# Half-tile projections of the 64-row tile on two column halves of the TensorE array

**Trace summary.** One profiled execution on the slowest core, in us unless ns is written; L12 is line 12 of the kernel. 1 busy time (PEld: TensorE's weight loads), 2 busy tenths in 40 slices (PEclk: granted clock), 3 DMA queues, 4 the chain that ended last, 5 costly groups with the idle time before them and its releaser, 6 DMA issues.

```text
span 1273.3 us, 24349 instructions; the slowest of 8 cores (1267.4 to 1273.3 us)
## 1 busy us (share of the span) xinstructions
PE 1238.8 (97%) x8268; PEld 712.2 (56%) x8268; DVE 689.0 (54%) x1290; ACT 371.5 (29%) x748; POOL 274.4 (22%) x395
## 2 busy tenths in 40 slices
PE   5899999999999999999999999999999999999997
PEld 2556544666546655665565466555555565565663
DVE  2744433444444456667466566775656665743344
ACT  3311200111202243443144344433433433310112
POOL 1111000100111222333133233332322311311102
PEclk9999999999999999999999999999999999999999
DMA  9166624645578912243888346469413373474462
GB/s 245 36 141 149 131 54 127 136 109 133 106 138 213 252 50 53 76 106 59 216 180 195 68 96 124 73 135 240 106 38 56 82 149 58 96 191 121 92 99 99
DMA packets 50590, 153.76 MB, mean 121 GB/s; under 512 B 6216, under 2 KB 9672, under 8 KB 50312
## 3 DMA queue, kind: packets, MB, share of 16 engines
q0 software_dynamic: 29664, 92.29, 39.9%
q1 hardware_dynamic: 17928, 58.57, 13.1%
q10 hardware_dynamic: 2880, 1.36, 0.5%
HBM read 190.92 MB, written 34.61 MB: 177 GB/s over the span
## 4 chain that ended last, share of the span: by engine, by line
PE 93%; DMA 2%; issue 2%; DVE 2%; ACT 0%; POOL 0%; DVEq 0%; ACTq 0%; POOLq 0%
PE ps L413 49%; PE ps L431 25%; PE ps L454 8%; PE ps L604 5%; PE ps L400 1%; PE ps L611 1%; PE ps L506 1%; DMA gus<-keep 1%; DMA gfms<-gfm 1%; PE ps L448 1%; PE ps L594 1%; PE ps L518 1%; DMA gus<-wgu 1%; PE ps L492 0%; PE ps L556 0%
## 5 line engine op out<-in xcount | busy, mean ns | idle before, releaser
L413 PE MATMUL ps<-hT,gus 128*128 128x384 bf16 (+1 forms) x3520 | 559.4, 316 | 5.6 <-DMA gus<-wgu 2.4
L413 PEld LDWEIGHTS ps<-hT,gus 128*128 128x128 bf16 x3520 | 341.7, 98 | 201.5 <-issue 12.4
L431 PE MATMUL ps<-wds,hid 128*128 128x512 bf16 (+1 forms) x1276 | 286.8, 379 | 1.2 <-DVE xres L1006 1.2
L731 ACT ACTIVATE th<-ps 128x384 f32<-128x384 f32 (+1 forms) x264 | 125.0, 473 | 543.1 <-PE ps L413 533.3
L983 DVE SCALAR_TENSOR_TENSOR th<-th,ps 128x384 f32<-128x384 f32 (+1 forms) x264 | 139.8, 529 | 242.5 <-ACT th L731 241.9
L431 PEld LDWEIGHTS ps<-wds,hid 128*128 128x128 bf16 (+1 forms) x1276 | 123.5, 99 | 142.4 <-issue 4.4
L1316 POOL TENSOR_TENSOR stat<-stat,mhalf 128x1 f32<-128x1 f32 x121 | 81.8, 677 | 469.8 <-DVE stat L939 455.0
L1006 DVE SCALAR_TENSOR_TENSOR xres<-ps,xres 128x512 f32<-128x512 f32 x140 | 96.5, 689 | 155.5 <-PE ps L431 155.5
L992 DVE TENSOR_TENSOR hid<-ps,th 128x384 bf16<-128x384 f32 (+1 forms) x220 | 116.8, 531 | 31.2 <-PE ps L413 18.6
L413 PE MATMUL ps<-wreg,gus 128*128 128x384 bf16 x704 | 118.2, 326 | 3.3 <-DVE wreg L960 3.3
L454 PE MATMUL ps<-wreg,hTm 128*128 128x512 bf16 (+1 forms) x552 | 115.2, 352 | 0.0
(11 more groups left out here) (113 smaller groups left out, 777.1 us busy)
## 6 DMA issues: line engine op xcount, KB each, us to landing
gus<-wgu POOLq DMA_DIRECT2D x70, 512.0 KB, 6.6
wds<-wd POOLq DMA_DIRECT2D x60, 384.0 KB, 7.1
gus<-keep POOLq DMA_DIRECT2D x40, 512.0 KB, 4.9
keep<-gus SPq DMA_DIRECT2D x29, 512.0 KB, 4.9
xres<-xin SPq DMA_DIRECT2D x18, 512.0 KB, 13.0
yout<-xres SPq DMA_DIRECT2D x17, 512.0 KB, 3.4
aside<-xres SPq DMA_DIRECT2D x12, 512.0 KB, 5.7
xres<-aside SPq DMA_DIRECT2D x12, 512.0 KB, 10.3
```

What stands on the lines that cost most here:

```text
L413: i = e.matmul(ps[:, b, 0:w], lhsT=gus[q % 3][:, half + kc * 128: half + (kc + 1) * 128], rhs=hT_cols(st, st + w)[:, kc, :], start=(kc == ...
L431: i = e.matmul(ps[0:cols, b, :], lhsT=hid_cols(c, j * P, j * P + cols), rhs=wds[m][:, c, :], start=(c == 0), stop=(c == HC - 1))
L731: e.activation(out=th[n % 2][:, 0:w], in_=ps[:, RING_NO["g", n] % 3, 0:w], func=AF.Tanh, scale=0.5).then_inc(S["a_th"], 1)
```

**Old kernel.**

- time, median of 3 runs: 1274.74 us (1274.6 to 1277.24)
- profiled execution, span of the slowest core: 1273.3 us
- spans of the 8 cores: 1267.4 to 1273.3 us
- granted TensorE clock, mean of each core: 0.996 to 0.999 of full speed
- TensorE matmul busy: 1238.8 us (97%) in 8268 matmuls
- VectorE busy: 689.0 us (54%)
- ScalarE busy: 371.5 us (29%)
- GpSimd busy: 274.4 us (22%)

**Reference program.**

```python
def _ffn_half(x, g, wg, wu, wd):
    h = _rmsnorm(x, g)
    return x + 0.5 * ((jax.nn.silu(h @ wg) * (h @ wu)) @ wd)

def _out_proj(ya, yg, g_a, g_g, w_out):
    return jnp.concatenate([_rmsnorm(ya, g_a), _rmsnorm(yg, g_g)], axis=-1) @ w_out

# for the prompt rows and for the sample rows:
#   x = _ffn_half(x, ffn1); z = _rmsnorm(x) @ w_in; ya = windowed attention(z); yg = chunked gMLP(z)
#   x = x + _out_proj(ya, yg); x = _ffn_half(x, ffn2); y = _rmsnorm(x)
```

**Patch.** In the second and fifth slots the 64-row tile's two down units (m = 0 and m = 1) of each half become one unit, placed ahead of the other tiles' m = 1 units. In it each of the 11 steps has two matmuls with the same 64 stationary columns: one takes the first 512 weight columns and writes partitions 0 to 63 of the bank, the other takes the second 512 and writes partitions 64 to 127. VectorE adds the two parts of that bank one after the other. The output projection of the 64-row tile is put on the two halves in the same way. Such a phase has 11 down units in place of 12, so what is placed by unit number moves with it.

```diff
@@ -61,6 +61,15 @@
     return GT * SLOTS[s][1] + j
 
 
+def has_last(s):
+    return SLOTS[s][1] == 2
+
+
+def whole_tiles(s):
+
+    return [j for j in slot_tiles(s) if not (has_last(s) and j == GT - 1)]
+
+
 def row_no(s, j):
 
     return GT + j if s == STAGED else tile_no(s, j) % NX
@@ -83,8 +93,13 @@
             if h == 1:
                 d1.append(len(units))
             for m in range(2):
-                for j in slot_tiles(s):
-                    dn[s, h, j, m] = len(dn)
+                if m == 1 and has_last(s):
+                    dn[s, h, GT - 1, 0] = dn[s, h, GT - 1, 1] = n_dn
+                    n_dn += 1
+                    units.append(("dn", s, h, GT - 1, 1))
+                for j in whole_tiles(s):
+                    dn[s, h, j, m] = n_dn
+                    n_dn += 1
                     units.append(("dn", s, h, j, m))
     return units, first, d1, gu, dn
 
@@ -147,10 +162,10 @@
     at = {u: (0, 0, k // 4, k % 4) for k, u in enumerate((14, 17, 20, 23, 28, 32, 36, 40))}
     phases = [(s, h) for s in range(len(SLOTS)) for h in range(2)]
     for (s, h), nxt in zip(phases[:-1], phases[1:]):
-        nd = 2 * len(slot_tiles(s))
+        nd = 2 * len(slot_tiles(s)) - has_last(s)
         start = FIRST[s] + len(slot_segs(s)) * HC if h == 0 else D1[s]
         for k in range(4):
-            at[start + nd // 2 - 1 + 2 * k] = nxt + (0, k)
+            at[start + len(slot_tiles(s)) - 1 + 2 * k] = nxt + (0, k)
             at[start + nd + 6 + 4 * k] = nxt + (1, k)
     return at
 
@@ -414,12 +429,25 @@
                                  rhs=hT_cols(st, st + w)[:, kc, :], start=(kc == 0), stop=(kc == KC - 1))
                 i.then_inc(S["pe_" + kind], 1)
 
+        def down_last(s, h):
+
+            d = DN_NO[s, h, GT - 1, 1]
+            e.wait_ge(S["d_wd1"], 64 * (2 * s + h + 1))
+            b = ring_bank("d", d)
+            for c in range(HC):
+                for m in range(2):
+                    i = e.matmul(ps[64 * m:64 * m + 64, b, :], lhsT=hid_cols(c, TOK - P, TOK - 64), rhs=wds[m][:, c, :],
+                                 start=(c == 0), stop=(c == HC - 1))
+            i.then_inc(S["pe_dn"], 1)
+
         def down(s, h, j, m):
+            if tile_no(s, j) == LAST:
+                down_last(s, h)
+                return
             d = DN_NO[s, h, j, m]
             si, last_si = (sum((k + 1) * P > g[0] for g in slot_segs(s)) - 1 for k in (j, j - 1))
             first = j == slot_tiles(s)[0]
             newseg = first or si != last_si
-            cols = 64 if tile_no(s, j) == LAST else P
             if first:
                 e.wait_ge(S[f"d_wd{m}"], 64 * (2 * s + h + 1))
             b = ring_bank("d", d)
@@ -428,7 +456,7 @@
                     e.wait_ge(S["v_hid"], gu_no(s, h * HC + HC - 2, si) + 1)
                 if m == 0 and newseg and c == HC - 1:
                     e.wait_ge(S["v_hid"], gu_no(s, h * HC + HC - 1, si) + 1)
-                i = e.matmul(ps[0:cols, b, :], lhsT=hid_cols(c, j * P, j * P + cols), rhs=wds[m][:, c, :],
+                i = e.matmul(bank(b), lhsT=hid_cols(c, j * P, (j + 1) * P), rhs=wds[m][:, c, :],
                              start=(c == 0), stop=(c == HC - 1))
             i.then_inc(S["pe_dn"], 1)
 
@@ -601,6 +629,10 @@
             e.wait_ge(S["v_ya"], 2 * gt)
             for kc in range(KC):
                 for nh in range(2):
+                    if gt == LAST:
+                        i = e.matmul(ps[64 * nh:64 * nh + 64, 6 + nh, :], lhsT=cT[:, kc, 0:64],
+                                     rhs=w_out(kc, nh * 512, (nh + 1) * 512), start=(kc == 0), stop=(kc == KC - 1))
+                        continue
                     i = e.matmul(ps[:, 6 + nh, :], lhsT=cT[:, kc, :], rhs=w_out(kc, nh * 512, (nh + 1) * 512),
                                  start=(kc == 0), stop=(kc == KC - 1))
             i.then_inc(S["pe_op"], 1)
@@ -994,8 +1026,7 @@
 
         def residual(s, h, j, m):
             d, gt = DN_NO[s, h, j, m], tile_no(s, j)
-            rows = 64 if gt == LAST else P
-            xr = xres[0:rows, row_no(s, j), m * 512:(m + 1) * 512]
+            xr = xres[:, row_no(s, j), m * 512:(m + 1) * 512]
             if h == 1:
                 e.wait_ge(S["v_dres"], DN_NO[s, 0, j, m] + 1)
             elif SLOTS[s][0] == 0:
@@ -1003,7 +1034,14 @@
             else:
                 e.wait_ge(S["v_x2"], gt)
             e.wait_ge(S["pe_dn"], d + 1)
-            e.scalar_tensor_tensor(out=xr, in0=ps[0:rows, RING_NO["d", d] % 3, :], scalar=0.25, in1=xr, op0=ALU.mult,
+            if gt == LAST:
+                for a in range(2):
+                    xr = xres[0:64, row_no(s, j), a * 512:(a + 1) * 512]
+                    i = e.scalar_tensor_tensor(out=xr, in0=ps[64 * a:64 * a + 64, RING_NO["d", d] % 3, :], scalar=0.25,
+                                               in1=xr, op0=ALU.mult, op1=ALU.add)
+                i.then_inc(S["v_dres"], 1)
+                return
+            e.scalar_tensor_tensor(out=xr, in0=bank(RING_NO["d", d] % 3), scalar=0.25, in1=xr, op0=ALU.mult,
                                    op1=ALU.add).then_inc(S["v_dres"], 1)
 
         def mix_mean(gt):
@@ -1160,8 +1198,9 @@
         def mix_residual(gt):
             e.wait_ge(S["pe_op"], gt)
             for a in range(2):
-                xr = xres[:, gt % NX, a * 512:(a + 1) * 512]
-                i = e.tensor_tensor(out=xr, in0=bank(6 + a), in1=xr, op=ALU.add)
+                rows, at = (64, 64 * a) if gt == LAST else (P, 0)
+                xr = xres[0:rows, gt % NX, a * 512:(a + 1) * 512]
+                i = e.tensor_tensor(out=xr, in0=ps[at:at + rows, 6 + a, :], in1=xr, op=ALU.add)
             i.then_inc(S["v_x2"], 1)
 
         def mix_early(gt, st):
@@ -1308,7 +1347,8 @@
 
             a, b = WD_PART[part]
             if part == 0 and (s, h) != (0, 0):
-                e.wait_ge(S["pe_dn"], DN_NO[(s, 0, slot_tiles(s)[-1], m) if h == 1 else (s - 1, 1, slot_tiles(s - 1)[-1], m)] + 1)
+                before, half = (s, 0) if h == 1 else (s - 1, 1)
+                e.wait_ge(S["pe_dn"], max(DN_NO[before, half, j, m] for j in slot_tiles(before)) + 1)
             e.dma_start(out=wds[m][:, a:b, :].rearrange("p c d -> p (c d)"),
                         in_=wd_d[SLOTS[s][0]][2 * h + m, :, a * 512:b * 512]).then_inc(S[f"d_wd{m}"], 16)
 
```

More of the change, by code:

```diff
@@ L73, in make_units @@
     d1 = []
+    n_dn = 0
     for s in range(len(SLOTS)):
```

**Effect.** Faster: a run takes 0.95% less time than it did.

The changed kernel takes 1262.94 us (median) against 1274.74 us before, 11.8 us less. The ratio is 0.9905, 95% interval 0.9891 to 0.9918, which is 12.1 us of the time before (10.5 to 13.9). The profiled execution took 1263.02 us, its slowest core spans 1261.5 us, and that is core 1, as it was before (1273.3 us): the two traces differ by 11.8 us.

What follows compares the result with a forecast made beforehand. TensorE was taken to bound the kernel: 10.3 us from the down projection and 1.8 from the output projection, together 12.1, less 1 to 2 us given back, about 10.5 gained, so 1264 us, range 1261.5 to 1272.

Steps and rivals of the forecast that it cites:

- TensorE bounds the kernel, so time taken from its matmuls comes off the end: Whole kernel: TensorE is 93% of the chain that ended last, with hardly a wait at the two places; 12.1 us together.
- A pair costs what one matmul did: 64-row tile's down projection: if halves run together, 88 matmuls become 44 pairs at 233 ns, 10.3 us less.
- matmuls that alternate between row halves: Sample scores, 16 ns each against 36 ns for attend matmuls on full rows; taken to speak for independent halves.
- Output projection, 1.8 us less: 64-row tile's output projection: 16 matmuls of 226 ns each become 8 pairs, 1.8 us less.
- 1 to 2 us given back, for less cover of the last norm of slot two and for switching the array's shape: Allowance against the 12.1 us saved, for one unit less ahead of that norm and for shape switches.
- the forecast's 10.5: Whole kernel: about 10.5 us gained, after the allowance of 1 to 2 us against 12.1 us.
- the forecast's own 0.6 us: Last norm of slot two: scaled rows wait 3.1 us for TensorE; one unit of about 2.5 us less leaves 0.6.
- The way to the other side, halves that run one after the other with only the lost cover and exposed loads left, about 1277 us: Rival at the 88 down matmuls: they stay at 233 ns or more; slower by over 0.2% was given 0.10.

**Why the prediction was right, and where it missed.**

**Main cause.** The two 64-column halves of the array run at the same time. The 88 down matmuls of the 64-row tile cost 20.5 us of TensorE time before and 10.3 us after; with the same merged unit on one half alone they cost 19.7 us, and the kernel took 1274.79 us, 0.9978 of the time of the kernel before on the same chip, where the change as made gives 0.9905.

**TensorE bounds the kernel, so time taken from its matmuls comes off the end.** Right. The rows lose 12.0 us (10.2 in the down units, 1.8 in the output projection) and the span of the profiled core loses 11.8. With the merged unit on one half alone, 9.4 us came back in the rows and 9.3 us in the time.

**A pair costs what one matmul did.** Right: 44 pairs at 234 ns against 88 matmuls at 233 ns. Before the change no row showed two column halves at once; the forecast leaned on matmuls that alternate between row halves and cost 16 ns each, where equally narrow ones on full rows cost 36. This pointed the right way without proving it. The Trainium skill's page "TensorEngine Tiling (Array Packing)", under Tiling Modes, Key Properties, states that different tiles of the array load weights and multiply in parallel. The trace agrees: 22 matmuls on two halves took 2.56 us, and 4.94 us on one.

**Output projection, 1.8 us less.** Right in size: 61.5 us of busy time became 59.7. From its start to the next unit it holds TensorE 1.85 us instead of 3.45, 1.6 us less, as its new 64-column shape brings an edge of 0.12 us. With this part alone undone the kernel took 1265.1 us beside 1263.36 us on the same chip.

**1 to 2 us given back, for less cover of the last norm of slot two and for switching the array's shape.** This is the step that missed: the traces show no give-back of that size, and the 1264 us forecast was 1.1 us above the 1262.94 measured. The times alone would not settle it, as the gain's interval (10.5 to 13.9 us) just reaches the forecast's 10.5. Two things were mis-sized.

The first is the cover, the time for which the norm's scaled rows lie ready before TensorE takes them. A cover that stays above nothing costs nothing, so the forecast's own 0.6 us gave no reason for a loss. And more was left than 0.6. The forecast took the moment at which the norm's scaled rows are ready, 613.97 us, as fixed against the down units, and so let one unit less cut the cover from 3.1 to 0.6 us. The chain that makes them starts at the end of an output projection, and it got shorter. After the change, the output projection, VectorE's statistic, GpSimd's step on it, the scaled rows and the transposes that take them:

```profile
605.03 3.62 PE L636 MATMUL ps<-wreg,cT 128*128 128x512 bf16 x16
...
611.49 0.15 DVE L971 TENSOR_SCALAR stat<-stat 128x1 f32<-128x1 f32 x1 [0.33 <-ACT junk L727]
...
611.80 0.56 POOL L1356 TENSOR_TENSOR stat<-stat,mhalf 128x1 f32<-128x1 f32 x1 [10.11 <-DVE stat L971]
...
612.53 0.85 DVE L984 TENSOR_SCALAR xsp<-xres,stat 128x1024 bf16<-128x1024 f32 x1 [0.17 <-POOL stat L1356]
...
616.05 0.61 PE L415 MATMUL ps<-maskss,xsp 128*128 128x128 bf16 x8
```

and before, the output projection, ScalarE's last read of the squares, and what VectorE did before it came to the statistic and, behind GpSimd, to the scaled rows:

```profile
603.70 3.62 PE L604 MATMUL ps<-wreg,cT 128*128 128x512 bf16 x16
...
609.87 0.19 ACT L695 ACTIVATION_READ_ACCUMULATOR junk<-xres 128x1 f32 x1
...
610.40 1.21 DVE L960 TENSOR_TENSOR hT<-ps,gfms 128x1024 bf16<-128x1024 bf16 x1
...
611.53 0.14 DVE L939 TENSOR_SCALAR stat<-stat 128x1 f32<-128x1 f32 x1
611.83 0.56 POOL L1316 TENSOR_TENSOR stat<-stat,mhalf 128x1 f32<-128x1 f32 x1 [9.65 <-DVE stat L939]
...
612.62 0.69 DVE L1006 SCALAR_TENSOR_TENSOR xres<-ps,xres 128x512 f32<-128x512 f32 x1 [0.94 <-PE ps L431]
```

Before, the squares were read by 610.06 us, but VectorE was on another tile's hT from 610.40 and came to the statistic only at 611.53. After, the squares end at 611.40 and the statistic starts at 611.49. Behind GpSimd's step there was a second queue: before, it ended at 612.39, but VectorE took a down unit's residual first and started the scaled rows at 613.22; after, it ended at 612.36 and they started at 612.53. From the end of the output projection to the rows being ready it was 613.97 - 607.32 = 6.65 us, and is now 613.38 - 608.65 = 4.73 us, 1.9 less. From the same end to the transposes it was 617.09 - 607.32 = 9.8 us and is now 616.05 - 608.65 = 7.4, one unit less as forecast. So the cover is 616.05 - 613.38 = 2.7 us, not 0.6. Part of the old lead was itself a queue on VectorE.

The second is the switch of the array's shape. A 64-column unit holds TensorE 2.50 us and a whole one 2.37, so the switch costs about 0.13 us. The kernel before already paid this around each 64-column down unit, eight times; the merged units pay it four times, and the output projection once anew. The forecast counted as a cost of the change what the change reduces. The Trainium skill's page "TensorEngine Tiling (Array Packing)", under Tiling Modes, Key Properties, says that changing the tiling mode drains TensorE. The trace agrees: the weight load behind a merged unit stood idle for 0.41 us and began only with its matmul.

**The way to the other side, halves that run one after the other with only the lost cover and exposed loads left, about 1277 us.** It did not happen. The kernel with one half alone shows what it would have been: the 88 matmuls back at 19.7 us, and 1274.79 us, 2.8 us (1.1 to 4.5) under the kernel before on the same chip and not 2 us over it. There the output projection is still on two halves, which is some 1.8 us of this; for a price of the lost cover nothing is left.

**What to carry to other kernels.**

On a kernel bound by TensorE, two matmuls with 64 stationary columns each are worth putting on the two column halves side by side. Here they share their stationary operand and differ only in what streams through, and the pair costs what one cost (234 ns for 512 columns). Issue them in turn, a pair at each step; with one half's run of 11 ahead of the other's, 6.1 of the 10.2 us of TensorE time were lost again (16.4 against 10.3 us). When you price lost cover, follow the chain from its start and not from its last time stamp, since part of the old lead can be a queue that moves too.

**What was not expected of the hardware.**

Two halves need not be strictly in turn to overlap. With 11 matmuls for one half queued ahead of 11 for the other, a unit took 4.10 us, against 4.94 us for 22 on one half and 2.56 us in turn. Four of the eleven pairs still ran together: the second half's first matmul started with the eighth of the first, so TensorE starts a matmul of a free half past some that wait for the busy one. Neither a limit to this nor its cause was tried.

Two streams of 512 columns by 128 rows into the array, with both halves writing one bank of PSUM in the merged down unit, showed no slowing against one stream: 234 ns a pair, 233 ns a single matmul before.
